# Order of the closing steps: last expert's normalisation and stores before those of three other tiles

### Which function is being tuned?

```python
def rms_norm(x, g):
    xf = x.astype(jnp.float32)
    xf = xf * lax.rsqrt(jnp.mean(xf * xf, axis=-1, keepdims=True) + RMS_EPS)
    return xf.astype(x.dtype) * g
...
    for e in range(N_EXPERTS):
        hid = jax.nn.silu(t @ w_expert_gate[e]) * (t @ w_expert_up[e])
        y = y + combine[:, e:e + 1] * (hid @ w_expert_down[e]).astype(jnp.float32)
...
    x = x + hier_moe(rms_norm(x, norm_ffn_g), ...)
...
    y_prompt = rms_norm(xp, final_norm_g)
    y_sample = rms_norm(xs, final_norm_g)
```

### What was edited?

On ScalarE the load of the square root's table (`warm(ACT.Sqrt)`) moves from ahead of the last expert's second hidden copy to behind it, and the last expert's root moves ahead of tile 2's square. On VectorE the scaling of the sum moves ahead of tile 0's normalisation, and the last expert's reciprocal and normalisation ahead of tile 1's. On GpSimd the last expert's two stores move ahead of tile 1's. Indices 1, 2, 3, 4 of `final_rows` are tiles 0, 1, 2, 3.

```diff
--- before.py
+++ after.py
@@ -658,14 +658,13 @@
                 pool.indirect_dma_start(o["y_prompt"][0], bass.IndirectOffsetOnAxis(ap=kept[:, ORDER.index(t):ORDER.index(t) + 1], axis=0),
                                         ob[:, t, :], None, bounds_check=SEQ - 1, oob_is_err=False).then_inc(f_late, 16)
             pool.wait_ge(ids_done, 1)
-            late_rows(2)
             pool.wait_ge(f_out, 16 * 2)
             pool.wait_ge(y15_done, 1)
             pool.indirect_dma_start(o["y_prompt"][0], bass.IndirectOffsetOnAxis(ap=idi[:, ROWS - 1:ROWS], axis=0),
                                     yb[:, 0, :], None, bounds_check=SEQ - 1, oob_is_err=False).then_inc(y_out[1], 16)
             pool.indirect_dma_start(o["y_sample"][0], bass.IndirectOffsetOnAxis(ap=ids[:], axis=0),
                                     yb[:, 0, :], None, bounds_check=DEC - 1, oob_is_err=False).then_inc(y_out[1], 16)
-            for j in (3, 4):
+            for j in (2, 3, 4):
                 late_rows(j)
 
 
@@ -1038,13 +1037,12 @@
                 for half in range(2):
                     for c in ((7, 8, 9) if half == 0 else (10, 11)):
                         ahead(c)
-                    if final and half:
-                        warm(ACT.Sqrt)
                     act.wait_ge(hid_mm, 2 * i + half + 1)
                     nc.scalar.activation(hh[:, 2 * half:2 * half + 2, :],
                                          ps[:, 4, 256 * half:256 * half + 256].rearrange("p (k n) -> p k n", k=2),
                                          ACT.Copy).then_inc(hid_hi, 1)
                 if final:
+                    warm(ACT.Sqrt)
                     return
                 ahead(12)
                 rows_hi(i + 1, 1 - par)
@@ -1099,12 +1097,11 @@
                     act.wait_ge(y15_sum, b + 1)
                     roots[0] += 1
                     nc.scalar.activation(sq15[:, hs], yb[:, 1, hs], ACT.Square, accum_out=sum15[:, b:b + 1]).then_inc(ach, 1)
-                last = roots[0]
+                act.wait_ge(ach, roots[0])
+                act.wait_ge(rs15, 1)
+                nc.scalar.activation(root15[:], sum15[:, 1:2], ACT.Sqrt, scale=1.0 / D, bias=sum15[:, 0:1]).then_inc(f_rt, 1)
                 act.wait_ge(f_rt, 2)
                 final_square(3)
-                act.wait_ge(ach, last)
-                act.wait_ge(rs15, 1)
-                nc.scalar.activation(root15[:], sum15[:, 1:2], ACT.Sqrt, scale=1.0 / D, bias=sum15[:, 0:1]).then_inc(f_rt, 1)
                 final_root(3)
                 final_square(4)
                 final_root(4)
@@ -1714,16 +1711,16 @@
                                            op0=ALU.mult, op1=ALU.add).then_inc(y15_sum, 1)
                 final_turn(1)
                 final_turn(2)
-                final_rows(1)
                 dve.wait_ge(ach, LAST_SQUARES)
                 V.tensor_scalar(sum15[:, 0:1], sum15[:, 0:1], 1.0 / D, EPS, ALU.mult, ALU.add).then_inc(rs15, 1)
-                final_rows(2)
+                final_rows(1)
                 turn_root(ROOTS[3] - 1, root15[:])
-                final_turn(3)
                 dve.wait_ge(dch, turned[ROOTS[3] - 1])
                 dve.wait_ge(y15_sum, 2)
                 V.scalar_tensor_tensor(out=yb[:, 0, :], in0=yb[:, 1, :], scalar=root15[:], in1=gb[:], op0=ALU.mult,
                                        op1=ALU.mult).then_inc(y15_done, 1)
+                final_rows(2)
+                final_turn(3)
                 final_rows(3)
                 final_turn(4)
                 final_rows(4)
```

### What does the profiler show before the change?

How to read it: one execution, slowest core, us unless ns; L and a number is a source line. 1 busy time by engine, 2 the same in 40 slices (tenths; PEclk the granted TensorE clock), 3 DMA queues, 4 the chain that set the end, 5 groups by cost and what they waited for, 6 DMA issues and landing times.

```text
span 843.6 us, 15839 instructions
## 1 busy us (share of the span) xinstructions
PE 821.1 (97%) x5378; PEld 748.1 (89%) x5378; DVE 588.7 (70%) x957; ACT 512.7 (61%) x935; POOL 87.6 (10%) x76
## 2 busy tenths in 40 slices
PE   8999999999999999999999999999999999999992
PEld 7999999999999999999999888888888888888881
DVE  6373332777677768467467126999989999989995
ACT  7343313666566656565525233488888887888884
POOL 0000000000000000000000001222223322223112
PEclk9999999999999999999999999999999999999996
DMA  9632213232133213332234746699999999999925
GB/s 274 139 103 83 67 44 95 82 109 75 36 104 107 59 54 108 102 101 75 79 123 157 270 177 204 236 371 372 380 377 374 368 368 367 364 368 367 351 70 193
DMA packets 135959, 163.54 MB, mean 194 GB/s; under 512 B 18599, under 2 KB 103719, under 8 KB 135914
## 3 DMA queue, kind: packets, MB, share of 16 engines
q1 hardware_dynamic: 129674, 149.53, 52.7%
q0 software_dynamic: 5952, 12.82, 5.4%
q10 hardware_dynamic: 288, 0.59, 0.2%
HBM read 151.61 MB, written 20.12 MB: 204 GB/s over the span
## 4 chain that ended last, share of the span: by engine, by line
PE 52%; DVE 3%; DMA 2%; issue 1%; ACT 1%; POOLq 0%; POOL 0%; ACTq 0%
PE ps L1748 15%; PE ps L1750 15%; PE ps L1749 15%; PE ps L2182 2%; PE ps L2094 1%; DMA xg<-sum_rows,idi 1%; PE ps L2101 1%; PE ps L2204 1%; DMA sum_rows<-yb,ydn 1%; PE ps L2086 0%; PE ps L2127 0%; PE ps L2128 0%; PE ps L2025 0%; DVE wl L1144 0%; PE ps L1953 0%
## 5 line engine op out<-in xcount | busy, mean ns | idle before, releaser
L1623 DVE TENSOR_TENSOR wl<-rawM,wh 128x1024 fp32r<-128x1024 f32 x189 | 223.9, 1220 | 14.3 <-ACT wh L980 12.4
L980 ACT ACTIVATE wh<-rawM 128x1024 fp32r<-128x1024 f32 x192 | 195.8, 1057 | 6.2 <-PE ps L1750 2.8
L1748 PE MATMUL ps<-hTh,wh 128*128 128x272 f32 (+2 forms) x448 | 131.0, 292 | 1.4 <-ACT qkv L804 1.0
L1750 PE MATMUL ps<-hTh,wl 128*128 128x272 f32 (+2 forms) x448 | 129.5, 289 | 0.0
L1749 PE MATMUL ps<-hTl,wh 128*128 128x272 f32 (+2 forms) x448 | 128.9, 288 | 0.0
L1748 PE MATMUL ps<-wh,xh 128*128 128x256 f32 (+1 forms) x384 | 124.3, 324 | 0.3 <-DVE xl L1669 0.3
L1750 PE MATMUL ps<-wh,xl 128*128 128x256 f32 (+1 forms) x384 | 121.7, 317 | 0.0
L1749 PE MATMUL ps<-wl,xh 128*128 128x256 f32 (+1 forms) x384 | 121.6, 317 | 0.0
L1748 PE MATMUL ps<-wh,hTh 128*128 128x384 f32 x256 | 90.0, 352 | 0.2 <-DVE mA L1254 0.2
L1748 PEld LDWEIGHTS ps<-hTh,wh 128*128 128x128 f32 x448 | 84.3, 188 | 3.0 <-ACT qkv L804 1.3
L1750 PE MATMUL ps<-wh,hTl 128*128 128x384 f32 x256 | 86.3, 337 | 0.0
(11 more groups left out here) (324 smaller groups left out, 1711.5 us busy)
## 6 DMA issues: line engine op xcount, KB each, us to landing
rawM<-in_w_expert_up SPq DMA_DIRECT2D x64, 512.0 KB, 9.2
rawM<-in_w_expert_down SPq DMA_DIRECT2D x64, 512.0 KB, 8.0
rawM<-in_w_expert_gate SPq DMA_DIRECT2D x64, 512.0 KB
rawA<-in_w_in SPq DMA_DIRECT2D x64, 192.0 KB, 3.0
rawA<-in_w_in SPq DMA_DIRECT2D x20, 512.0 KB, 5.3
rawA<-in_w_attn_branch SPq DMA_DIRECT2D x8, 512.0 KB, 3.5
rawA<-in_w_out SPq DMA_DIRECT2D x8, 512.0 KB, 4.2
x<-in_x_prompt SPq DMA_DIRECT2D x4, 512.0 KB, 6.7
```

The costliest lines, as they stand in the source:

```text
L980: nc.scalar.activation(wh[:, (c + 1) % S, :], rawM[:, slot, :], ACT.Copy).then_inc(m_hi, 1)
L1623: V.tensor_tensor(wl[:, sl, :], rawM[:, slot, :], wh[:, sl, :].bitcast(F32), ALU.subtract).then_inc(m_lo, 1)
L1748: T.matmul(out, sh, mh_, start=start, stop=False, **kw)
L1750: return T.matmul(out, sl, mh_, start=False, stop=stop, **kw)
```

### What were the times without the change?

| | |
|---|---|
| median of 3 runs | 845.69 us (845.28 to 847.25) |
| profiled execution | span 843.6 us, from the first to the last instruction; its own time is not recorded apart from the three above |
| PE busy | 821.1 us (97%) |
| DVE busy | 588.7 us (70%) |
| ACT busy | 512.7 us (61%) |
| POOL busy | 87.6 us (10%) |
| last fortieth of the span | PE 2, DVE 5, ACT 4, POOL 2 tenths busy |
| mean granted TensorE clock | 0.992 |

### Faster or slower?

Run time stayed within half a per cent, up by 0.23%.

The kernel after takes 847.88 us (median of 20 runs, 847.40 to 849.33), the kernel before 845.92 us in 20 runs beside it (845.28 to 847.25). The ratio is 1.0023, 95% interval 1.0016 to 1.0029: slower by 2.0 us, clear of the noise, inside 0.3%.

A forecast was written before the change was run, and what follows sets the result against it. A closing relay bounds the end, with GpSimd's queue pacing five indirect stores. Table load, tile 0's later normalisation and its store's landing delay the first store, summing to 2.4 to 2.8 us: 848.3 us, range 846.8 to 849.3.

The forecast's parts named there:

- The queue sets the end, not the data: Closing indirect stores on GpSimd: the queue's pace, not readiness of data, spaces five stores, 5.54 us for four steps.
- the earlier root: ScalarE, last expert's root ahead of tile 2's square: buys nothing, since five stores must leave anyway.
- The wait for the landing: SyncE's store of tile 0 lands 2.6 us after issue, at 834.65; first indirect store starts 0.9 us later, at 835.5.
- The table load: ScalarE, 1.28 us load behind the copy: starts about 823.7 to 823.9, moves everything of ScalarE behind it back 0.6 us.
- Tile 0's normalisation: VectorE: waits for the squares ending at 830.6, runs 830.7 to 832.0; store issued at 832.05 instead of 830.58.
- the sum of 2.4 to 2.8 us: End of kernel: last indirect store starts at 840.6 to 841.05 against 838.27, so 2.4 to 2.8 us later.
- the longer first step between stores: GpSimd's queue: four steps of 1.28 us each, plus a longer first one of about 0.4 us.
- slower by over 0.3%: Whole kernel: chance 0.51, against 0.45 for within 0.3% and 0.04 for faster by over 0.3%.

### Why was the prediction right in the mechanism and too long in one term?

**The outcome and its main cause.** The prediction was 848.3 us with a range of 846.8 to 849.3; 847.88 us was measured, 2.0 us slower than before (845.92 us). The forecast started from 845.69 us, the median of three runs, so it stood for a loss of 2.6 us; that the kernel before came out at 845.92 us in 20 runs, 0.23 us higher, is luck that brought the forecast time closer than the forecast loss. The main cause is that the five closing indirect stores, which leave GpSimd's queue at a nearly fixed pace of about 1.3 us (the first step 1.6 to 1.7 us), start 2.11 us later, counted from the start of VectorE's last hidden product (L1632 before, L1629 after), which stands just ahead of the changed stretch and shifts by itself between executions. The first used to be tile 1's, which waits only for its own normalisation. Now it is the last expert's, which waits for a normalisation that is ready later and, as it overwrites rows of tile 0, until SyncE's store of tile 0 has landed, 2.63 us behind its issue. With that order of stores alone changed in the kernel before, the first store started 1.39 us later against the last hidden product, and the kernel took 848.17 us, against 847.22 us for the kernel before on the same chip (1.0011 times as long, 1.0001 to 1.0022). There the normalisation and the landing ended together, so it does not show which of the two held the store. With the wait for tile 0's landing taken out of the kernel after, by storing tile 0 in GpSimd's queue too, the first store started 1.21 us earlier: that much of the 2.11 us is the landing's, beyond what the last expert's normalisation would have cost alone.

**The parts of the 2.11 us.** The moved table load gives 0.57 us: moved alone, it put the first indirect store from 10.55 to 11.12 us behind the last hidden product, and put back in the kernel after, it took that distance from 12.66 to 12.11 us. The order of stores gives 1.39 us. The remaining 0.15 us is left to the new order on VectorE, where the scaling of the first half's sum now stands ahead of tile 0's normalisation: from the start of the last expert's product to the start of that normalisation it is 1.51 us in all three traces without this order (829.26 - 827.75 before, 830.57 - 829.06 with only the load moved, 830.50 - 828.99 with only the stores' order changed) and 1.69 us after (831.66 - 829.97).

**The queue sets the end, not the data: right.** The forecast was that five stores leave at the queue's own pace once the first is let go, and that the earlier root therefore buys nothing. The distance from first to last store was 5.54 us before and 5.55 us after. The last expert's normalisation did end 0.5 us earlier, at 10.49 instead of 11.01 us from the hidden product, and the stores did not follow. With tile 0 stored as a sixth store of the queue, the first store started 1.21 us earlier and the last at 18.20 instead of 18.21 us; the kernel took 847.96 us, against 845.80 us for the kernel before on the same chip.

**The wait for the landing: right.** It was forecast at 2.6 us and measured at 2.63 us, and the first store started 0.90 us behind it, as forecast. That it is this wait and not the normalisation which binds in the kernel after is shown by the same run with six stores, and by the times: landed at 835.59, normalised at 834.32.

**The table load: right.** Before, it ran from 822.85 us while the transposes of the hidden values were still at work, and cost the copy behind them about 0.9 us that VectorE's own work covered; behind the copy it cost ScalarE's squares 0.60 us (first square at 3.06 instead of 2.46 us from the hidden product). This reached the last expert's product through the sample tile's normalisation, which needs ScalarE's root and stands ahead of the product on VectorE. In the kernel before that normalisation ended at 827.68 us and the gathered rows, the other thing that the product needs, landed at 827.72 us, so 0.57 of the 0.60 us came through to the product (6.14 instead of 5.57 us from the hidden product). It gave TensorE nothing back: the low part of the hidden values (L1638 before, L1635 after) starts 2.60 us from the hidden product in both kernels, since VectorE was splitting weights until then. The kernel with only this load moved took 846.35 us, 0.9996 times the one before on its chip (0.9986 to 1.0005), so its 0.57 us shows in the trace alone and not in the time. Two more loads in the same place did show in both: 3.04 us in the trace, and in time 851.17 us, 1.0061 times the kernel before, so ScalarE has no slack there. The Trainium skill, ScalarE: Activation LUTs, section "What ACT_TABLE_LOAD costs", gives 1283 ns for the load, and the trace agrees (1.28 us). The same section adds a drain of about 1380 ns, 2.66 us for a switch; here the measurement decides: three loads in a row (square root, SiLU, square root) each took 1.51 to 1.52 us, small activation included. By the section's 2.66 us the two more loads would have cost 5.3 us, an estimate; they cost 3.04 us.

**Tile 0's normalisation: mis-sized, and the step that failed.** The forecast let it wait until both squares of the last expert's rows were summed (830.6 us), which put tile 0's store 1.47 us later. But it stands behind one small instruction, the scaling of the first half's sum, and the count that this waits for is reached with the first half's square (of the closing squares it counts the sample tile's, tile 0's, tile 1's and the last expert's first half). In the trace of the kernel after it starts at 831.59 us, ahead of the second read-out at 831.98. So tile 0's normalisation came 0.75 us later (7.83 against 7.08 us from the hidden product), 0.57 of it the table load's, and its store was issued 0.73 us later, not 1.47 us. For the first indirect store 2.77 us was forecast (835.5 against 832.73) and 2.11 us measured: these 0.74 us more than cover the 0.66 us that were too much, as the steps from tile 0's issue to the first indirect store came out 0.08 us longer than forecast (3.53 against 3.45 us). Without it the sum of 2.4 to 2.8 us would have been 1.7 to 2.1 us, under 0.3% (2.5 us), where "slower by over 0.3%" got the larger chance and 0.23% was measured. The lower end of the sum also let the longer first step between stores, about 0.4 us, fall away; it did not: the first step was 1.63 us, against 1.68 us before. The number was in the code: the wait's count against the squares issued ahead of it.

**Why undoing one part does not undo the loss.** With GpSimd's old order put back in the kernel after, nothing came back (848.53 us, 1.0020 times the kernel before on its chip; first store at 12.99 us instead of 12.66, in an execution in which the last expert's product waited for its gathered rows and started 0.45 us later). On VectorE tile 1's normalisation now stands behind the last expert's and is ready only about when tile 0's store has landed.

**Why the wait is there.** The Trainium skill, DMA: Bandwidth & Descriptors, section "Two DMAs through the same engine are not ordered", says that order between two transfers is had only by waiting for the first one's semaphore before the second is issued. No run here shows what would happen without it; the wait was never taken away while both stores wrote the same rows.

### What carries over to other kernels?

Where a queue lets stores go at a pace of its own and ends the program, count its stores and find the earliest moment at which the first may start; making one store's data ready sooner is worth nothing unless it moves that moment. Put first the store that waits for no other transfer, and let it cover the landing that the others need; this pays only where that store's data is ready first, and putting only the queue's old order back in the kernel after gave nothing. A wait on a counter ends with the event that the count names, often earlier than the group of work that it seems to stand for, so count before sizing it.

### What did the runs show of the hardware that was not expected?

- The first indirect store behind an idle stretch took longer: 1.38 us before and 1.33 us after, the last 0.98 us. From start to start it was 1.68 and 1.63 us for the first pair and 1.28 us for the last two. In the runs in which a normalisation on VectorE came last ahead of the last expert's store, that first store took 1.15 us.
- Stretches with unchanged work shift between executions by as much as the whole effect: in eight kernels with the same work up to there, the last hidden product started anywhere between 821.90 and 824.04 us. The difference between the two profiled spans was 3.9 us where the medians differ by 2.0 us.
